# Hybrid decoder step on eight cores: the memory key and value tiles ahead of the query tiles, and the own tokens normalized in one pass

**Profiler page.** The page is one execution under the profiler, slowest core; times in us unless marked ns, Lnnn a source line. Parts: engine busy times, 40 slices in busy tenths (PEclk is TensorE's granted clock), DMA queues, the critical chain, the costliest instruction groups (busy, mean ns, idle before and its releaser), DMA issues.

```text
span 612.0 us, 12827 instructions; the slowest of 8 cores (610.0 to 612.0 us)
## 1 busy us (share of the span) xinstructions
PE 597.8 (98%) x4594; PEld 581.7 (95%) x4594; DVE 335.5 (55%) x656; ACT 191.8 (31%) x315; POOL 108.1 (18%) x114
## 2 busy tenths in 40 slices
PE   6999999999999999999999999999999999999995
PEld 5988789999999999999999999999999999999995
DVE  2567987474343377475647547564643664654112
ACT  1448731332423252124412112441232252401002
POOL 0000101111111131133213113331311340120001
PEclk9999999999999999999999999999999999999999
DMA  7999736953324334454434435444343533879992
GB/s 228 324 340 310 225 92 196 311 190 110 111 87 164 92 126 130 130 169 138 128 128 130 130 123 166 143 130 130 130 129 124 165 119 104 258 213 295 296 295 82
DMA packets 28733, 105.39 MB, mean 172 GB/s; under 512 B 3680, under 2 KB 5504, under 8 KB 28032
## 3 DMA queue, kind: packets, MB, share of 16 engines
q1 hardware_dynamic: 28384, 104.06, 54.1%
q10 hardware_dynamic: 288, 0.52, 0.4%
HBM read 99.72 MB, written 4.85 MB: 171 GB/s over the span
## 4 chain that ended last, share of the span: by engine, by line
PE 92%; DMA 3%; DVE 2%; issue 1%; ACT 1%; DVEq 0%; SPq 0%; ACTq 0%
PE xp L1216 36%; PE ob L1198 32%; PE xp L1198 5%; PE m L1252 4%; PE m L1245 2%; DMA h_t<-x_own 1%; PE ob L1153 1%; PE m L1329 1%; DMA raw<-w_head 1%; PE ob L1168 1%; PE xp L1168 1%; PE xp L1153 1%; PE xp L1173 1%; PE ob L1173 1%; PE ob L1156 1%
## 5 line engine op out<-in xcount | busy, mean ns | idle before, releaser
L1198 PE MATMUL ob<-u_own,raw 128*128 128x129 f32 (+1 forms) x1376 | 170.9, 278 | 4.7 <-DVE u_own L743 4.4
L1198 PEld LDWEIGHTS ob<-u_own,raw 128*128 128x128 f32 x1376 | 163.5, 193 | 8.3 <-issue 8.1
L698 POOL TENSOR_TENSOR row_lo<-raw,row_hi 128x256 fp32r<-128x256 f32 x80 | 70.1, 877 | 387.5 <-ACT row_hi L545 387.4
L1216 PE MATMUL xp<-u_hi,row_hi 128*128 128x344 f32 x480 | 108.3, 334 | 0.0
L1216 PE MATMUL xp<-u_hi,row_lo 128*128 128x344 f32 x480 | 101.7, 320 | 0.0
L1216 PE MATMUL xp<-u_lo,row_hi 128*128 128x344 f32 x480 | 101.6, 320 | 0.0
L869 DVE SCALAR_TENSOR_TENSOR room<-room,par_sb 128x1028 f32<-128x1028 f32 x60 | 83.7, 1395 | 25.3 <-ACT room L565 21.1
L545 ACT ACTIVATE row_hi<-raw 128x256 fp32r<-128x256 f32 x80 | 33.0, 414 | 193.8 <-PE xp L1216 189.5
L1216 PEld LDWEIGHTS xp<-u_lo,row_hi 128*128 128x128 f32 x480 | 80.7, 188 | 0.0
L1216 PEld LDWEIGHTS xp<-u_hi,row_lo 128*128 128x128 f32 x480 | 80.4, 188 | 0.0
L1216 PEld LDWEIGHTS xp<-u_hi,row_hi 128*128 128x128 f32 x480 | 77.2, 189 | 0.0
(11 more groups left out here) (275 smaller groups left out, 641.7 us busy)
## 6 DMA issues: line engine op xcount, KB each, us to landing
raw<-w_main SPq DMA_DIRECT2D x80, 640.0 KB, 4.1
raw<-w_out SPq DMA_DIRECT2D x44, 512.0 KB, 5.6
raw<-w_head SPq DMA_DIRECT2D x23, 512.0 KB, 10.7
x_row_sb<-x_row SPq DMA_DIRECT2D x4, 896.0 KB, 15.0
kv_room<-cs_rows SPq DMA_DIRECT2D x4, 512.0 KB, 6.5
kv_room<-mem SPq DMA_DIRECT2D x1, 1024.0 KB, 13.9
own<-keys SPq DMA_DIRECT2D x1, 1024.0 KB, 7.5
own<-vals SPq DMA_DIRECT2D x1, 1024.0 KB, 11.6
```

Source lines behind the costliest of these rows:

```text
L698: pool.tensor_tensor(row_lo[r][:], raw[t % RAW_SLOTS][:, KT * P:], row_hi[r][:].bitcast(F32), ALU.subtract).then_inc(row_low, 1)
L1198: mm = pe.matmul(bank(t)[:, 0:n], raw[t % RAW_SLOTS][:, k * P:(k + 1) * P], v, start=k == 0 and first_out(t), stop=k == KT - 1 and last_ou ...
L1216: mm = pe.matmul(xp[:, p, 0:PIECE], wt, u[:, k, p * PIECE:(p + 1) * PIECE], start=k == 0 and n == 0, stop=k == KT - 1 and n == 2)
```

**Old kernel.**

| | us |
|---|---|
| median of 3 runs | 613.82 (613.57 to 686.12) |
| profiled execution, its own time | 613.81 |
| its span, slowest core (5) | 612.0 |
| spans of the eight cores | 610.0 to 612.0 |
| TensorE busy | 597.8 (98%) |
| VectorE busy | 335.5 (55%) |
| ScalarE busy | 191.8 (31%) |
| GpSimd busy | 108.1 (18%) |
| HBM read / written | 99.72 MB / 4.85 MB |

**Task.**

```python
def mem_kv(mem, mem_norm_w, w_mem_kv):
    kv = rmsnorm(mem, mem_norm_w) @ w_mem_kv          # 256 memory tokens, D = 1024, keys and values
    k, v = jnp.split(kv, 2, axis=-1)
...
def mixer_layer(x, mk, mv, buf_a, buf_s, h0, ...):
    u = rmsnorm(x, norm_w)
    proj = u @ w_in
    cb, cc, ch, cz, sz, sxbc, sdt, mq, mz, gr = jnp.split(proj, idx, axis=-1)
    ...                                               # short convolution, Mamba-2 scan
    o = mem_attention(mq.reshape(bt, L, MEM_HEADS, MEM_HEADDIM), mk, mv)
    y_m = (jax.nn.silu(mz) * o.reshape(bt, L, ATTN_W)) @ w_m_out
    g = jax.nn.sigmoid(gr).reshape(bt, L, N_BRANCH, D_MODEL)
    merged = g[:, :, 0] * y_a + g[:, :, 1] * y_s + g[:, :, 2] * y_m
    return x + merged @ w_o, new_buf_a, new_buf_s, h_new
```

**Patch.** The tile list now begins with the sixteen key and value tiles, and the eight query tiles follow. The rest of the change makes room for that:

- mem is loaded first, in two halves, with only the slice of the parameters that holds the norm weights ahead of it; x_own follows in one piece behind two weight tiles, the row's pieces behind the sixth, and the other parameters and constants after them. `ones` is set by GpSimd and not loaded.
- TensorE's first key tile waits for each slice of mem's high and low part by itself; ScalarE makes four high slices, the high part of tile 0's weights, and four more.
- The sum of squares of mem moves behind the third key tile, and the reading of the first two key tiles behind that; the sum of squares of the own tokens moves behind the eighth key tile.
- `u_own` is written once, weighed and scaled by eight instructions at step 9, so the query tiles are taken out of PSUM by a copy.
- Squares and high parts of the row move to steps 7 to 14 and 9 to 20 of the head (from 11 to 18 and 11 to 22), its sum behind the first query tile (tile 16, from tile 20). The dt product stays behind tile 22, its transposing at step -1.
- The four 1 MB transfers of the memory caches and outputs, issued at step 2, are issued at steps 2, 5, 8 and 11.
- The warm-up has 22 matmuls in place of 8.

```diff
--- before.py
+++ after.py
...
-WARM_UP = 8
+WARM_UP = 22
...
-TILES = EARLY_TILES + KV_TILES + MAIN_TILES + OUT_TILES
+TILES = KV_TILES + EARLY_TILES + MAIN_TILES + OUT_TILES
 NT = len(TILES)
-T_KV = len(EARLY_TILES)
-T_MAIN = T_KV + len(KV_TILES)
+T_KV = 0
+T_Q = len(KV_TILES)
+T_MAIN = T_Q + len(EARLY_TILES)
...
-        return NTH[t] % 5
+        return (NTH[t] + 3) % 5
...
-AT_MEM_LOW, AT_MEM_SUM = T_KV - 3, T_KV
+AT_MEM_SUM = T_KV + 2
+AT_OWN_SUM = T_KV + 7
 AT_OWN_SCALE = T_KV + 9
-AT_SQUARE = T_KV + 3
-def at_high(k): return T_KV + 3 + (3 * k + 1) // 2
+AT_SQUARE = T_KV + 7
+def at_high(k): return T_KV + 9 + (3 * k + 1) // 2
 def at_low(k): return AT_DT_PRODUCT + 1 + (k + 1) // 2
 AT_ROW_SUM = AT_SQUARE + KT + 1
@@ block.sync: the first transfers @@
-            sp.dma_start(par[:], par_d).then_inc(par_in, 16)
+            sp.dma_start(par[:, C_NW:C_FN], par_d[:, C_NW:C_FN]).then_inc(norm_in, 16)
             for h in range(2):
-                sp.dma_start(x_own[:, halves[h], :], x_own_d[:, halves[h], :]).then_inc(own_in[h], 16)
+                sp.dma_start(keys_t[:, halves[h], :], mem_d[:, halves[h], :]).then_inc(mem_in[h], 16)
             load(1)
-            sp.dma_start(ones, consts_d[:, 0:P]).then_inc(ones_in, 16)
-            for t in range(2, 5):
+            sp.dma_start(x_own, x_own_d).then_inc(own_in, 16)
+            for t in range(2, 6):
                 load(t)
-            sp.dma_start(keys_t, mem_d).then_inc(mem_in, 16)
-            for t in range(5, 10):
-                load(t)
-            sp.dma_start(consts[:, P:], consts_d[:, P:]).then_inc(consts_in, 16)
-            sp.dma_start(w_dt[:], w_dt_d).then_inc(dt_in, 16)
             for i in range(4):
                 sp.dma_start(x_row[:, 2 * i:2 * i + 2, 0:PRE], x_row_d[:, 2 * i:2 * i + 2, :]).then_inc(row_in[i], 16)
-                load(2 * i + 10)
-                load(2 * i + 11)
+                load(2 * i + 6)
+                load(2 * i + 7)
+            sp.dma_start(w_dt[:], w_dt_d).then_inc(dt_in, 16)
+            sp.dma_start(consts[:, P:], consts_d[:, P:]).then_inc(consts_in, 16)
+            sp.dma_start(par[:, 0:C_NW], par_d[:, 0:C_NW]).then_inc(par_in, 16)
+            sp.dma_start(par[:, C_FN:], par_d[:, C_FN:]).then_inc(par_in, 16)
+            for t in range(14, 18):
@@ block.sync: the caches, main part @@
                     sp.dma_start(keys_c, keys_d).then_inc(keys_in, 16)
+                if s == 5:
                     sp.dma_start(vals_c, vals_d).then_inc(vals_in, 16)
+                if s == 8:
                     sp.wait_ge(*read_of(T_OF["k", KT - 1]))
                     sp.dma_start(p_keys_d, keys_t).then_inc(kv_saved, 16)
+                if s == 11:
                     sp.wait_ge(v_kept, 4)
                     sp.dma_start(p_vals_d, vals).then_inc(kv_saved, 16)
@@ block.scalar @@
-            act.dma_start(raw[0][:, columns(halves[0])], w_head_d[0][:, columns(halves[0])]).then_inc(w_first, 16)
-            act.dma_start(raw[0][:, columns(halves[1])], w_head_d[0][:, columns(halves[1])]).then_inc(w_loaded[0], 16)
+            act.dma_start(raw[0][:, 0:KT * P], w_head_d[0]).then_inc(w_loaded[0], 16)
             act.wait_ge(eps_set, 1)
             act.activation(small[:, 60:61], eps[:], ACT.Square).then_inc(table_in, 1)
+            act.wait_ge(norm_in, 16)
             for h in range(2):
-                act.wait_ge(own_in[h], 16)
-            act.activation(own_sq, x_own, ACT.Square).then_inc(own_squared, 1)
-            act.wait_ge(own_summed, 1)
-            act.activation(rs_own, m0[:, 0:W], ACT.Sqrt, scale=1.0 / D, bias=eps[:]).then_inc(own_root, 1)
-            act.wait_ge(par_in, 16)
-            act.wait_ge(mem_in, 16)
-            for k in range(KT):
-                act.activation(mem_hl[:, k, 0, :], keys_t[:, k, :], ACT.Copy, scale=pc_of(C_MN, k)).then_inc(mem_high, 1)
-            act.wait_ge(own_added, 1)
-            act.activation(mem_sq, keys_t, ACT.Square).then_inc(mem_squared, 1)
+                act.wait_ge(mem_in[h], 16)
+                for k in range(halves[h].start, halves[h].stop):
+                    act.activation(mem_hl[:, k, 0, :], keys_t[:, k, :], ACT.Copy, scale=pc_of(C_MN, k)).then_inc(mem_high, 1)
+                if h == 0:
+                    high_kv(0)
...
                 if is_kv(u + 1):
                     high_kv(u + 1)
+                if u == 0:
+                    act.activation(mem_sq, keys_t, ACT.Square).then_inc(mem_squared, 1)
+                if u == AT_OWN_SUM - 2:
+                    act.wait_ge(own_in, 16)
+                    act.wait_ge(mem_added, 1)
+                    act.activation(own_sq, x_own, ACT.Square).then_inc(own_squared, 1)
+                if u == AT_OWN_SUM + 1:
+                    act.wait_ge(own_summed, 1)
+                    act.activation(rs_own, m0[:, 0:W], ACT.Sqrt, scale=1.0 / D, bias=eps[:]).then_inc(own_root, 1)
@@ block.gpsimd @@
-            for i in range(2):
-                pool.wait_ge(own_in[i], 16)
+            pool.memset(ones, 1.0).then_inc(ones_in, 1)
+            pool.wait_ge(own_in, 16)
             pool.tensor_copy(x_row[:, :, PRE:], x_own).then_inc(row_own, 1)
@@ block.vector: ahead of the loop @@
-            dve.wait_ge(par_in, 16)
-            dve.wait_ge(own_in[0], 16)
-            for k in range(KT):
-                if k == KT // 2:
-                    dve.wait_ge(own_in[1], 16)
-                dve.tensor_scalar(u_own[:, k, :], x_own[:, k, :], pc_of(C_NW, k), None, ALU.mult).then_inc(own_weighed[k // 4], 1)
-            dve.wait_ge(own_squared, 1)
-            did(dve.tensor_tensor(own_sq[:, 0:4, :], own_sq[:, 0:4, :], own_sq[:, 4:8, :], ALU.add))
-            settled()
-            did(dve.tensor_tensor(own_sq[:, 0:2, :], own_sq[:, 0:2, :], own_sq[:, 2:4, :], ALU.add))
-            settled()
-            dve.tensor_tensor(n_even[:, 0:W], own_sq[:, 0, :], own_sq[:, 1, :], ALU.add).then_inc(own_added, 1)
-            dve.wait_ge(own_root, 1)
-            dve.reciprocal(rs_own, rs_own).then_inc(own_rs, 1)
-            dve.wait_ge(own_rs, 1)
@@ block.vector: finish @@
                 elif kind == "q":
-                    read(dve.tensor_tensor(q[:, i, 0:CW], out, rs_own[:, 4:HW], ALU.mult))
+                    read(dve.tensor_copy(q[:, i, 0:CW], out))
@@ block.vector: ahead of the loop and in it @@
+            dve.wait_ge(norm_in, 16)
+            for k in range(KT):
+                dve.wait_ge(mem_high, k + 1)
+                dve.scalar_tensor_tensor(mem_hl[:, k, 1, :], keys_t[:, k, :], pc_of(C_MN, k), mem_hl[:, k, 0, :].bitcast(F32),
+                                         ALU.mult, ALU.subtract).then_inc(mem_low, 1)
+            low_kv(0)
...
-                if u == T_KV:
+                if is_kv(u + 1):
+                    low_kv(u + 1)
+                if u == 0:
...
-                if is_kv(u + 1):
-                    low_kv(u + 1)
+                if u == AT_OWN_SUM - 1:
+                    dve.wait_ge(own_squared, 1)
+                    did(dve.tensor_tensor(own_sq[:, 0:4, :], own_sq[:, 0:4, :], own_sq[:, 4:8, :], ALU.add))
+                    settled()
+                    did(dve.tensor_tensor(own_sq[:, 0:2, :], own_sq[:, 0:2, :], own_sq[:, 2:4, :], ALU.add))
+                    settled()
+                    dve.tensor_tensor(n_even[:, 0:W], own_sq[:, 0, :], own_sq[:, 1, :], ALU.add).then_inc(own_added, 1)
+                if u == T_Q:
+                    dve.wait_ge(par_in, 32)
...
-                if finishes and TILES[t][0] != "c":
+                if u == AT_MEM_SUM + 1:
+                    for first in range(AT_MEM_SUM):
+                        finish(first)
+                if finishes and TILES[t][0] != "c" and t >= AT_MEM_SUM:
...
+                if u == AT_OWN_SCALE:
+                    dve.wait_ge(own_root, 1)
+                    dve.reciprocal(rs_own, rs_own).then_inc(own_rs, 1)
+                    dve.wait_ge(own_rs, 1)
                     for k in range(KT):
-                        dve.wait_ge(mem_high, k + 1)
-                        dve.scalar_tensor_tensor(mem_hl[:, k, 1, :], keys_t[:, k, :], pc_of(C_MN, k), mem_hl[:, k, 0, :].bitcast(F32),
-                                                 ALU.mult, ALU.subtract).then_inc(mem_low, 1)
-                if u == AT_OWN_SCALE:
-                    dve.wait_ge(own_done, T_KV)
-                    dve.tensor_tensor(u_own[:], u_own[:], middle(rs_own, KT), ALU.mult).then_inc(own_scaled, 1)
+                        dve.scalar_tensor_tensor(u_own[:, k, :], x_own[:, k, :], pc_of(C_NW, k), rs_own, ALU.mult, ALU.mult).then_inc(own_scaled, 1)
@@ block.tensor: kv_tile @@
                     for v in range(2):
+                        if t == 0:
+                            pe.wait_ge((mem_high, mem_low)[v], k + 1)
                         pe.matmul(out, chunk(kv_hi[r], k), mem_hl[:, k, v, :], start=k == 0 and v == 0, stop=False)
@@ block.tensor: dt_product @@
-                pe.wait_ge(*read_of(T_OF["k", KT - 1]))
```

(18 more changed lines are left out.)

21 lines of the change are left out of this document (6 added, 15 removed).

**Outcome.** The edit hardly moved the run time (+0.31%).

The changed kernel takes 616.17 us (median of 20 runs, 614.32 to 618.01), beside 614.17 for the kernel before. The ratio is **1.0031, with a 95% interval of 1.0023 to 1.0039**: no change at 2%, and 0.3% slower. The forecast of 615.2 us was 1.0 us short, inside its range.

What follows compares the result with a forecast made beforehand. TensorE's chain of waits was taken as the bound. First main tile at 81.2 + 1.9 + 0.8 + 1.1 = 85.0 us, 1.4 later than 83.57, gives 615.2 us from 613.81; 8-in-10 range 611.5 to 618.5.

Steps and rivals of the forecast that it cites:

- The division at the first main tile: Span split where the first main tile starts, 83.57 us before; the 528.4 us behind it stay, only the head changes.
- The start: First key tile, waiting for mem and weights: starts at 12.3 us, ends about 16.9, with 1.7 us of waiting.
- rival D: First tile starts no later, mem and weights landing by 8.5 us: start 11, head 83.5, 613.9 us; chance 0.08.
- The value tiles: VectorE and ScalarE overloaded between second and fifth value tile by the own normalization: 1.9 us added, bounds 0 and 3.5.
- The bank rotation: Sixth query tile waits for VectorE's read of the fourth, held up by the row's reciprocals: 0.8 us, between 0 and 1.8.
- The clock: TensorE's clock may fall in the gap after warm-up, slowing the first and second key tiles: 1.1 us, bounds 0 and 3.6.
- the two small sums: Two small sums in the head's work, estimated at about 1.0 us together.
- What was costed at nothing: Added warm-ups, earlier row transfers, later main-tile weight loads, spread 1 MB transfers, mem cut in two: no time added.
- the memory sum without its wait: Memory sum moved behind the third key tile no longer waits; its earlier 1.33 us wait is gone.
- rival A: In the head VectorE and ScalarE keep up and the clock holds: 611.4 to 612.4 us; chance 0.27.
- rival C: Key and value stretch never gets dense, clock stays at 1.2 GHz: over 23 us more, 637 us or more; chance 0.02.
- rival B: Clock low through second and third key tile, or late in slowest core: 617 to 619.5 us; chance 0.18.

Runs made afterwards that it cites:

- Experiment 5: Changed kernel with the own tokens' sum and scaling one step earlier, scaling split over two steps, w_dt scaling left at step 10: 615.85 us, 0.9994 of the kernel before.
- the five executions counted above: Five profiled executions with 22 warm-ups and the changed tile order; the second key tile was 0.7 to 1.5 us longer on 7 of 40 cores.
- experiment 2: Changed kernel with the old warm-up of 8 matmuls instead of 22: 615.53 us, 1.0022 of the kernel before.
- experiment 8: Kernel before the change with 22 warm-up matmuls instead of 8: 615.77 us, 1.0000 of the kernel before.
- experiment 4: Changed kernel with the four 1 MB transfers all issued at step 2 again: 616.58 us, 1.0042 of the kernel before.
- experiment 6: Changed kernel with 34 warm-up matmuls and five filler matmuls inside the first key tile: 615.48 us, 0.9999 of the kernel before.

**Why the forecast held, step by step.**

**The division at the first main tile** held. Predicted 528.4 us behind it; on the profiled run's cores 528.3 to 528.6. The time moved by what the head moved, plus 0.1 outside the span (1.89 for 1.8).

**The start** held. Predicted 12 to 12.5 us for the first key matmul and 16.9 for the tile's end; core 5 has 12.57 and 17.15, core 0 11.99 and 17.06. So on core 0 the start came 0.3 early and the waiting inside the tile was 2.2 us for 1.7, which cancel. On the six other cores the start is 10.5 to 11.6, and the tile ends at 14.8 to 16.0. Those are near rival D's start, and it didn't help, as the slowest core sets the time. (Rival D's own figures don't fit together: 85.0 less the 1.3 us of a start at 11 is 83.7, which gives its 613.9; a head of 83.5 gives 613.7.) Mem's first half was in use at 9.08 us (9.5); the second had landed when ScalarE turned to it at 11.64 (11.2).

**The value tiles** held: 23.9 - 21.8 = 2.1 us against 1.9, with a wait on low weights in the fifth and one on high weights ahead of the seventh. Experiment 5 shows the cause.

**The bank rotation** was over-sized: 0.3 us (the row on own_q above) for 0.8, within its bounds of 0 to 1.8. The reads ended 8.9 us after the row sum's start and not 9.3 (reciprocals of 5.68 us for 5.8, and three reads in 1.29 for 1.5), and the sixth query tile had no need of them before 8.8 and not 8.5, since row sum and query tiles were longer.

**The clock** was under-sized: 1.5 us on core 0 for 1.1. In kind it was right, a fall after the gap and a slow second tile. But I took it as a value between a fall and none, and the time is a maximum: it holds the full price of a fall whenever one of the eight cores pays it and is late enough. Here one did, for 1.5; in two of the five executions counted above none did.

**The miss of 1.0 us**, on the profiled execution: 0.7 in the head (85.71 for 85.0), 0.2 in the main part (528.6 for 528.4), 0.1 outside the span. In the head the first tile's end gave +0.2, the clock +0.4, the value tiles +0.2, the bank -0.5, a row sum of 1.5 for 1.28 +0.2, and eight query tiles of 1.84 for 1.8 +0.3; the two small sums took the 1.0 reckoned. That is 0.8, and 0.1 of it is rounding. The nearness is in part luck: the over-sized bank wait hid 0.5 of the 1.3 us that the other terms fell short, and one core of eight paid for its clock. Without that, core 5 would have been the slowest at 612.7, some 614.6 us, below the forecast.

**What was costed at nothing** stayed there for the added warm-ups (experiments 2 and 8) and the memory sum without its wait (24.30 in the trace, no idle time). For the transfers three steps apart "nothing is to be gained" was too strong: together they made TensorE wait 0.5 to 1.0 us on three cores of experiment 4, though the time doesn't show it clear of noise. Rivals A and C didn't come; B came in size only for single runs (617.1, 617.1 and 618.0 of the 20).

**What to carry to other kernels.**

When the time is the slowest of several cores, cost an event that strikes each core by chance at its full price once a run is likely to have one, and look at the spread of the spans before and after, not only at the slowest trace. Read that price from the work it lengthens and not from the means of struck and other cores, which differ in more. A longer warm-up that still ends before the data are there need not help: the clock can fall during the first waits and be low in the first tile that has none, while a clock that was low all along had recovered by then; fill the pauses up to dense work or leave the warm-up short. And when a step is moved for one engine's sake, move only it: what hangs on the same constant may pass its transfer.

**What I had not expected of the hardware.**

- The same kernel takes 614.3, 615.9, 633.4 and 614.7 us on chips A to D (the kernel before, medians). On C the mean granted clocks are 0.947 to 0.975 by core, with a level of 0.81, between the two, for whole stretches, as on core 4 of the changed kernel (columns as above):

```profile
50.00:60.00 10.00, 10.00 (x40) 0.81 0.56 166
60.00:70.00 10.00, 10.00 (x51) 0.85 0.44 131
70.00:80.00 10.00, 9.66 (x87) 1.00 0.77 218
```

  The Trainium skill (TensorE: Matmul & The Clock Gate, on the peak-current limiter) states a clock of 13/16 once three cores of a die run dense matmuls, held while the load lasts. Chip C's 0.81 agrees in size, but here it is let go by 70 us with TensorE as busy as before, and in the profiled runs on chips A, B and D the cores' mean clocks are 0.991 or more.
- A granted clock of 1.00 in the record isn't proof: core 5 of experiment 2 shows 1.00 over a tile that took 3.75 us for 16 records, where 2.08 is full pace. Its trace has no entry on the clock before 17.6 us. In such a kernel the mean clock misleads: in experiment 2 the spans with a mean above 0.995 are the longer ones (612.7 against 612.2).
- A 0.5 MB piece of mem that lands by 12.6 us on seven cores landed at 15.2 on the eighth in one run of experiment 6, the slowest of its twelve.
